# Routing two of three token tiles as their logits come, in a one-core mixer and mixture-of-experts step

## The chip, the core and the metric

The kernel runs as one program on one NeuronCore of a Trainium2 chip. The metric is device microseconds for one execution. The engines are TensorE (PE), VectorE (DVE), ScalarE (ACT), GpSimd (POOL) and SyncE (SP, which only issues DMAs here). Each engine runs its own instruction list in order; they wait for each other through semaphores.

## What is computed

One decoder layer for 320 token rows (256 of a prompt, 64 new samples), in fp32: a mixer, then a two-level mixture of experts over 32 experts, then a gated per-layer embedding. The part that the change touches is the routing and the start of the expert work:

```python
def hier_moe(x, w_rg, b_rg, w_re, b_re, w_eg, w_eu, w_ed):
    g_logits = (x @ w_rg + b_rg).astype(jnp.float32)
    g_prob = jax.nn.softmax(g_logits, axis=-1)
    _, g_idx = lax.top_k(g_logits, 1)
    e_logits = (x @ w_re + b_re).astype(jnp.float32).reshape(N, N_EXPERT_GROUPS, EXPERTS_PER_GROUP)
    e_sel = jnp.take_along_axis(e_logits, g_idx[:, :, None], axis=1)[:, 0]
    e_val, e_idx = lax.top_k(e_sel, TOP_K_INNER)
    e_w = jax.nn.softmax(e_val, axis=-1) * jnp.take_along_axis(g_prob, g_idx, axis=1)
    ...
    for e in range(N_EXPERTS):
        h = jax.nn.silu(x @ w_eg[e]) * (x @ w_eu[e])
        out = out + combine[:, e:e + 1] * (h @ w_ed[e]).astype(jnp.float32)
...
    gate = jax.nn.sigmoid((rmsnorm(h, g_ple) @ w_ple_gate).astype(jnp.float32))
    h = h + ((p @ w_ple).astype(jnp.float32) * gate).astype(h.dtype)
```

## The kernel before, in words

The 320 rows are three tiles of 128, 128 and 64 rows. All order is written out by hand: each engine has one block of code, and `then_inc` and `wait_ge` on named semaphores tie them together. An instruction that waits holds everything behind it on its engine.

**Mixer and routing.** PE multiplies by `w_out` tile by tile (L846), turns the rows (`turn_h`) and makes the router's logits (`logits`, L863). DVE adds (`add_mixed`), normalises, copies the turned rows (`copy_turned`) and reads the logits. When the logits of all three tiles are there, DVE does the top-1 group and the top-2 experts for all tiles together (L1525 to L1553) and signals `memb_s`. PE then counts, with nine small matmuls (L893, L896), which place each row has in its expert's list, and signals `pos_s`. DVE makes `place` and `place_b` from it, compares them with slot numbers (`choose`), and PE turns that into row numbers (`pick_slots`, L907). The numbers for the first pair of experts come first (`first_slots`, `pick_slots(q, 0)`); POOL gathers those rows (`gather_rows`), PE turns them (`turn_x`), and the numbers for all pairs follow (`choose(1, PAIRS)`, `pick_slots(q, 1)`, `all_slots`).

**Embedding products.** `ple_product(n)`, n = 0 to 5, multiplies the 256-wide embedding of tile n // 2 by one half of `w_ple` (L882), and ACT copies the result out (`copy_ple`, L1139). They stand in PE's list between the steps of the routing.

**Experts.** The 32 experts are 16 pairs, one pair a round. A pair's six 2 MB weight matrices stream through a ring of six slots, and each slot is two units (u = 0 to 11). For a unit ACT rounds the raw weights to fp32r (`high`, L1183), DVE subtracts to get the low part (`low`, L1656), and PE multiplies by both (L935, L936; the last block of an odd unit by the raw weights, L938). SP loads a slot again when PE has finished its second unit (`load_slots`). The rows themselves are split the same way: ACT makes `xz` and the high part of `xr` (`high_x`, L1145, L1148), DVE the low part (`low_x`, L1628, semaphore `xr_ready`). PE starts a round's first unit when `xr_ready` and that unit's `lo_ready` are there. In the first round units 4 and 5 do not exist, `turn_weights` (three transposes) stands in front of unit 2, and unit 6 follows unit 3. ACT's copy of the gate and up products (`copy_gu`, L1191) waits for unit 1 and unit 3.

ACT's list at this place is: the row scale L1130, two exponentials (L1132 and L1134, for the weights of the chosen experts; they wait for `ex_in` and `ex2_in` from DVE), then `high(0)`, and from there the list shown below. The two signals are set here:

```python
            V.tensor_tensor(grp_x, grp[:, :, 0:NG], bc(top[:, :, 0:1], NG), ALU.subtract).then_inc(ex_in, 1)
...
            V.tensor_tensor(m_t, top[:, :, 1:2], top[:, :, 0:1], ALU.subtract).then_inc(ex2_in, 1)
```

Of the kernel before, what the change touches and what calls it, by code (L numbers as in the profile page):

```python
# [92 lines left out]
def build(nc, x_prompt, x_sample, state_pool, p_prompt, p_sample, g_mix, w_in, w_pool, pool_scale,  # L93
# [4 lines left out]
    with ctx:  # L98
# [50 lines left out]
        with ExitStack() as mixer:  # L149
# [12 lines left out]
            sa("spacer", [P, 36 + NG * NS])  # L162
# [92 lines left out]
        ext_flat = ext[:, :, :].rearrange("p g n -> p (g n)")  # L255
        taken = [432]
# [451 lines left out]
        def _(pe):  # L708
# [147 lines left out]
            def logits(t):  # L856
# [3 lines left out]
                if t == TILES - 1:  # L860
                    pe.wait_ge(lg_f, t)
# [11 lines left out]
            def ple_product(n):  # L873
# [6 lines left out]
                need(pe, ple_f, n - 1 if n > 3 else 0)  # L880
# [10 lines left out]
            for t in range(TILES):  # L891
                for c in range(t + 1):
                    mm(ps[:, PLACES, t * NE:(t + 1) * NE], before if c == t else ones_b, memb[:, c, :],  # L893
                       start=c == 0, stop=c == t)
            for c in range(TILES):
                last = mm(ps[:, PLACES, TILES * NE:(TILES + 1) * NE], ones_b, memb[:, c, :],  # L896
                          start=c == 0, stop=c == TILES - 1)
            last.then_inc(pos_s, 1)

            def pick_slots(q, n):  # L900

                bank, pairs_n = ((FIRST_IDX, 1), (IDX, PAIRS))[n]
                pe.wait_ge(sel_r, 2 * q + n + 1)
                for i in range(pairs_n):
                    for t in range(TILES):
                        both = sel[:, t, 2 * i:2 * i + 2, :].rearrange("p e s -> p (e s)")
                        last = mm(ps[:, bank, 3 * i:3 * i + 3], both, tok[:, t, :],  # L907
                                  start=t == 0, stop=t == TILES - 1)
                last.then_inc(idx_s, 1)
# [42 lines left out]
            def step(n, i, q, first, last):  # L952
# [4 lines left out]
                for u in range(UNITS):  # L957
# [10 lines left out]
                    if isinstance(n, int) and n == 0 and u == 2:  # L968
                        turn_weights()
# [96 lines left out]
        def _(act):  # L1066
# [69 lines left out]
            def copy_ple(n):  # L1136
                t, half = n // 2, n % 2
                act.wait_ge(ple_s, n + 1)
                acti(ple[0:ROWS[t], t, half * BLOCK:(half + 1) * BLOCK], ps[0:ROWS[t], ple_bank[n], :],  # L1139
# [59 lines left out]
            def step(n, i, q, first, last):  # L1199
# [12 lines left out]
                if isinstance(n, int) and n == 0:  # L1212
# [5 lines left out]
                    high(1)  # L1218
                    copy_ple(2)
                    copy_ple(3)  # L1220
                    high(2)
                    copy_ple(4)
                    act.wait_ge(pads, 1)
                    high_x(n)
                    high(3)
                    copy_ple(5)
# [88 lines left out]
        def _(dve):  # L1315
# [171 lines left out]
            def read_logits(t):  # L1487
                dve.wait_ge(lg_s, t + 1)
                r = ROWS[t]
                V.scalar_tensor_tensor(out=lg_all[0:r, t, :],  # L1490
                                       in0=ps[0:r, LOGIT_ROWS, t * (NG + NE):(t + 1) * (NG + NE)],
                                       scalar=stat[0:r, 11, t:t + 1], in1=b_row[0:r, :],
                                       op0=ALU.mult, op1=ALU.add).then_inc(lg_f, 1)

            for t in range(TILES - 1):
# [7 lines left out]
            dve.wait_ge(b_in, 32)  # L1503
            dve.wait_ge(lg_s, TILES - 1)
            for t in range(TILES - 1):
                read_logits(t)
            link(V.memset(lg_all[:, TILES - 1, :], 0.0))
            link(V.memset(grp[:, :, NG:8], -BIG))
# [4 lines left out]
            read_logits(TILES - 1)  # L1513
            dve.wait_ge(lg_f, TILES)

            def bc(a, n):
                return a.to_broadcast([P, TILES, n])

            def groups(a):
# [347 lines left out]
```

## Time and profile before

| what | value |
|---|---|
| median of 3 runs | 672.87 us (672.44 to 673.28) |
| profiled execution, its own time | 671.81 us |
| its span, first to last instruction | 669.6 us |
| mean granted TensorE clock | 0.992 |
| busy share of the span: PE, DVE, ACT, POOL | 96%, 82%, 72%, 21% |
| HBM traffic over the span | 369 GB/s |

The profiled execution took 2.2 us outside its span, and it was 1.06 us faster than the median. Busy shares are means over stages that are bound by different things: the routing and the first round lie at about 113 to 173 us, the rounds of the experts follow until about 610 us.

### The profile page before, as it was taken

The numbers are of one execution on the slowest core, as the hardware profiler recorded it, in microseconds if no ns is written. First come the engines' busy times: TensorE is split into PE (matmuls) and PEld (weight loads), VectorE is DVE, ScalarE is ACT, GpSimd is POOL, SyncE is SP. The second block draws the span as 40 slices with busy tenths as digits, with TensorE's granted clock in tenths as the row PEclk, the third lists the DMA queues.
The fourth block names the chain that finished last, engine by engine and source line by source line (L and its number), as shares of the span: only waits on it lengthen the run. The fifth ranks groups of instructions, "written<-read, shape, count | busy, mean of one in ns | idle before, by whom it ended". The sixth has DMA issues, their size and how long they took to land.

```text
span 669.6 us, 8763 instructions
## 1 busy us (share of the span) xinstructions
PE 645.5 (96%) x2861; PEld 452.0 (67%) x2861; DVE 548.2 (82%) x580; ACT 482.3 (72%) x458; POOL 140.0 (21%) x149
## 2 busy tenths in 40 slices
PE   9999999799999999999999999999999999998995
PEld 4567554367777777777777777677777777776442
DVE  3258123789999999999999999999999998997644
ACT  3210201659999998999999898889889888983443
POOL 4000000213151331314133140412313131410000
PEclk9999999899999999999999999999999999998998
DMA  9987933489899999999999999999999999978301
GB/s 294 388 279 311 396 128 146 167 310 361 348 405 410 430 427 427 426 429 425 428 427 430 423 428 429 426 428 428 429 426 427 429 428 428 425 323 299 151 17 63
DMA packets 32337, 237.71 MB, mean 355 GB/s; under 512 B 8924, under 2 KB 10268, under 8 KB 19509
## 3 DMA queue, kind: packets, MB, share of 16 engines
q1 hardware_dynamic: 26589, 231.33, 84.4%
q0 software_dynamic: 4624, 5.08, 2.2%
q10 hardware_dynamic: 1104, 1.05, 0.5%
q8 instruction: 11, 0.18, 0.1%
q14 instruction: 9, 0.07, 0.0%
HBM read 233.14 MB, written 14.17 MB: 369 GB/s over the span
## 4 chain that ended last, share of the span: by engine, by line
PE 65%; DMA 12%; DVE 11%; issue 6%; ACT 4%; DVEq 0%; POOL 0%; POOLq 0%; ACTq 0%; SPq 0%
PE ps L935 14%; PE ps L936 13%; DMA ring<-in_w_eu_dram 9%; DVE ring_low L1656 8%; PE ps L938 7%; PE ps L846 5%; PE ps L1047 5%; PE ps L949 5%; DMA ring<-in_w_eg_dram 3%; ACT hi L1183 3%; PE ps L713 3%; PE ps L752 3%; PE ps L759 3%; PE ps L746 3%; PE ps L882 1%
## 5 line engine op out<-in xcount | busy, mean ns | idle before, releaser
L1656 DVE TENSOR_TENSOR ring_low<-ring,hi 128x1536 fp32r<-128x1536 f32 (+1 forms) x189 | 373.7, 2018 | 14.8 <-ACT hi L1183 14.2
L1183 ACT ACTIVATE hi<-ring 128x1536 fp32r<-128x1536 f32 (+1 forms) x189 | 316.0, 1699 | 39.3 <-PE ps L936 11.7
L935 PE MATMUL ps<-hi,xr 128*128 128x512 f32 x444 | 189.8, 428 | 1.2 <-DVE ring_low L1656 1.2
L936 PE MATMUL ps<-ring_low,xr 128*128 128x512 f32 x441 | 172.8, 392 | 0.0
L654 POOL DMA_INDIRECT moe_rows<-yo,cur x30 | 57.4, 1913 | 295.2 <-DVE yo L1636 295.2
L935 PE MATMUL ps<-hi,hr 128*128 128x512 f32 x224 | 94.0, 420 | 7.9 <-DVE hr L1667 5.9
L935 PEld LDWEIGHTS ps<-hi,xr 128*128 128x128 f32 x444 | 83.4, 188 | 27.1 <-issue 8.0
L936 PEld LDWEIGHTS ps<-ring_low,xr 128*128 128x128 f32 x441 | 83.1, 188 | 22.9 <-issue 7.2
L936 PE MATMUL ps<-ring_low,hr 128*128 128x512 f32 x224 | 88.6, 396 | 0.0
L1191 ACT ACTIVATE gu<-ps 128x512 f32<-128x512 f32 x64 | 70.4, 1100 | 3.9 <-PE ps L938 3.9
L949 PEld LDWEIGHTS ps<-fold,gu 128*128 128x128 f32 x512 | 61.6, 192 | 16.5 <-issue 11.8
L938 PE MATMUL ps<-ring,xz 128*128 128x512 f32 x126 | 64.3, 592 | 0.0
L935 PEld LDWEIGHTS ps<-hi,hr 128*128 128x128 f32 x224 | 42.5, 190 | 27.3 <-DVE ring_low L1656 9.6
L949 PE MATMUL ps<-fold,gu 128*128 128x48 f32 x512 | 60.8, 272 | 0.1
L936 PEld LDWEIGHTS ps<-ring_low,hr 128*128 128x128 f32 x224 | 42.7, 191 | 9.4 <-issue 0.8
L636 POOL DMA_INDIRECT xg<-hn_rows,cur x17 | 34.0, 2002 | 23.1 <-POOL cur L628 14.0
L1636 DVE TENSOR_TENSOR yo<-ps,yo 64x1024 f32<-64x1024 f32 x30 | 36.6, 1219 | 0.5
L846 PE MATMUL ps<-ring,mixT 128*128 128x512 f32 (+1 forms) x96 | 35.5, 596 | 0.0
L1047 PE MATMUL ps<-ring,nT 128*128 128x512 f32 (+1 forms) x96 | 35.1, 595 | 0.0
L938 PE MATMUL ps<-ring,h 128*128 128x512 f32 x64 | 32.6, 591 | 0.0
L1166 ACT ACTIVATE yo<-ps 64x1024 f32<-64x1024 f32 x30 | 30.6, 1021 | 0.7
L938 PEld LDWEIGHTS ps<-ring,xz 128*128 128x128 f32 x126 | 23.7, 188 | 5.4
(246 smaller groups left out, 546.4 us busy)
## 6 DMA issues: line engine op xcount, KB each, us to landing
ring<-in_w_eu_dram SPq DMA_DIRECT2D x32, 2048.0 KB, 17.3
ring<-in_w_eg_dram SPq DMA_DIRECT2D x31, 2048.0 KB, 16.2
ring<-in_w_ed_dram SPq DMA_DIRECT2D x31, 2048.0 KB, 18.0
ring<-in_w_in_dram SPq DMA_DIRECT2D x2, 2048.0 KB, 18.2
ring<-in_w_out_dram SPq DMA_DIRECT2D x2, 2048.0 KB, 22.2
ring<-in_w_ple_gate_dram SPq DMA_DIRECT2D x2, 2048.0 KB, 12.4
moe_rows<-xg SPq DMA_DIRECT2D x1, 2560.0 KB, 8.6
more_rows<-xg SPq DMA_DIRECT2D x1, 2560.0 KB, 15.4
```

What stands on the lines that cost most here:

```text
L636: nc.gpsimd.indirect_dma_start(xg[:, :], None, hn_rows, bass.IndirectOffsetOnAxis(cur[:, 0:1].bitcast(U32), 0), bounds_check=NT - 1, oob_i ...
L654: nc.gpsimd.indirect_dma_start(rows, bass.IndirectOffsetOnAxis(cur[0:SLOTS, 1 + e:2 + e].bitcast(U32), 0), yo[mine, :], None, bounds_check ...
L846: last = mm(ps[at_half(t, half), h_bank[t] + half, :], mixT[:, k, t * P:t * P + r], w, start=k == 0, stop=k == KC - 1)
L935: mm(out, parts, hi(n, u)[:, cut], start=begin, stop=False)
L936: done = mm(out, parts, lo(n, u)[:, cut], start=False, stop=end)
L938: done = mm(out, z, raw(n, u)[:, cut], start=begin, stop=end)
L949: done = mm(p_t[:, c, j, :], gu[:, c, j, :], fold[:, :], start=True, stop=True)
L1047: done = mm(ps[at_half(t, half), 2 * t + half, :], nT[:, k, t * P:t * P + r], w, start=k == 0, stop=k == KC - 1)
L1183: acti(hi(n, u), raw(n, u)[:, 0:split(u)], ACT.Copy).then_inc(hi_ready, counted(u, first, last))
L1191: acti(gu[:, c, :, :].rearrange("p j q -> p q j"), p_gu[:, c, :].rearrange("p (q j) -> p q j", j=4), ACT.Copy).then_inc(gu_copied, 1)
L1636: V.tensor_tensor(y, out[mine, :, :], y, ALU.add).then_inc(y_added, 1)
L1656: V.tensor_tensor(lo(n, u), raw(n, u)[:, 0:split(u)], hi(n, u).bitcast(F32), ALU.subtract).then_inc(lo_ready, counted(u, first, last))
```

## The change

DVE routes tile 0 completely and tile 1 up to its masked expert logits as soon as their logits are there (`route_group`, `route_expert`), and finishes tile 1 behind `add_mixed(2)`; only tile 2 is routed behind the last logits. PE counts tiles 0 and 1 ahead of two products (0 and 1) and tile 2 behind them; the products 4 and 5 become one block that works on both halves of the output partitions (`ple_last_product`) and waits for four copies. The first pair's selection has its own small tile (`first_sel`, in the unused `spacer`). `grp_x`, `m_t` (with `ex_in` and `ex2_in`), `tok`, `oh2` and `place_b` are made behind the first row numbers, and `pick_slots(q, 1)` moves behind unit 0. On DVE `low(0)` stands ahead of `choose`, which is now over all pairs, and `low(2)` ahead of `all_slots`; on ACT `high(2)` stands ahead of the copies 2 and 3.

```diff
@@ PE
-                if t == TILES - 1:
-                    pe.wait_ge(lg_f, t)
+                need(pe, lg_f, t)
...
-            for n in range(3):
-                ple_product(n)
-
-            pe.wait_ge(memb_s, 1)
+            def ple_last_product():
+
+                t = TILES - 1
+                pe.wait_ge(ple_f, 2 * t)
+                for k in range(2):
+                    for half in range(2):
+                        done = mm(ps[at_half(t, half), ple_bank[2 * t + half], :], pT[:, k, t * P:t * P + NS],
+                                  w_ple_sb[:, k, half * BLOCK:(half + 1) * BLOCK], start=k == 0, stop=k == 1)
+                done.then_inc(ple_s, 2)
...
             pe.wait_ge(const_s, 4)
...
+            pe.wait_ge(memb_s, TILES - 1)
+            count_members(0)
+            count_members(1)
+            ple_product(0)
+            ple_product(1)
+            pe.wait_ge(memb_s, TILES)
+            count_members(2)
+            count_members(TILES).then_inc(pos_s, 1)
...
+                    if isinstance(n, int) and n == 0 and u == 1:
+                        pick_slots(q, 1)
+                    if isinstance(n, int) and n == 0 and u == 3:
                         turn_weights()
...
                 pick_slots(q, 0)
                 if isinstance(q, int):
+                    ple_product(2)
                     ple_product(3)
-                    ple_product(4)
                     pe.wait_ge(most_r, 1)
                 turn_x(q * ROUNDS)
-                pick_slots(q, 1)
                 if isinstance(q, int):
-                    ple_product(5)
+                    ple_last_product()
+                else:
+                    pick_slots(q, 1)
@@ DVE
+            def route_group(t):
+
                 dve.wait_ge(lg_s, t + 1)
                 r = ROWS[t]
...
+                last.then_inc(lg_f, 1)
+                dve.wait_ge(lg_f, t + 1)
+                link(V.max(out=group_top[:, t, :], in_=grp[:, t, :]))
+                link(V.max_index(g_u[:, t, :], group_top[:, t, :], grp[:, t, :]))
+                link(V.tensor_copy(g_n[:, t, 0:1], g_u[:, t, 0:1]))
...
+            def route_expert(t):
+
+                r = ROWS[t]
+                link(V.max(out=top[:, t, :], in_=em[:, t, :]))
+                link(V.max_index(top_u[:, t, :], top[:, t, :], em[:, t, :]))
+                link(V.tensor_copy(top_n[:, t, 0:2], top_u[:, t, 0:2]))
+                link(V.tensor_scalar(oh1[:, t, :], e_row[:, :], top_n[:, t, 0:1], None, ALU.is_equal))
+                V.scalar_tensor_tensor(out=memb[0:r, t, :], in0=e_row[0:r, :], scalar=top_n[0:r, t, 1:2],
+                                       in1=oh1[0:r, t, :], op0=ALU.is_equal, op1=ALU.add).then_inc(memb_s, 1)
...
                 copy_turned(t)
...
+                route_group(t)
+                if t == 0:
+                    route_expert(t)
             add_mixed(TILES - 1)
+            route_expert(TILES - 2)
             copy_turned(TILES - 1)
             inverse_root(TILES - 1).then_inc(rinv_s, 1)
             dve.wait_ge(rinv_s, 1)
...
+            route_group(TILES - 1)
+            route_expert(TILES - 1)
+            dve.wait_ge(memb_s, TILES)
...
             dve.wait_ge(pos_s, 1)
...
+            link(V.tensor_tensor(first_place.rearrange("p (t e) d -> p t e d", t=TILES),
+                                 tmp[:, :, 0:2].unsqueeze(3).to_broadcast([P, TILES, 2, 2]),
+                                 places[:, :, 0:2].unsqueeze(3).to_broadcast([P, TILES, 2, 2]), ALU.add))
...
             first_slots(0, link)
 
+            V.tensor_tensor(place[:, :, :], tmp, places, ALU.add)
             link(V.tensor_reduce(m_1[:, 0, :], ps[:, PLACES, TILES * NE:(TILES + 1) * NE], AX.X, ALU.max))
             V.tensor_copy(most[:, :], m_1[:, 0, :]).then_inc(most_r, 1)
             dve.wait_ge(most_r, 1)
+            numbers = e_row[:, :].unsqueeze(1).to_broadcast([P, TILES, NE])
+            V.tensor_tensor(grp_x, grp[:, :, 0:NG], bc(group_top[:, :, 0:1], NG), ALU.subtract).then_inc(ex_in, 1)
+            V.tensor_tensor(m_t, top[:, :, 1:2], top[:, :, 0:1], ALU.subtract).then_inc(ex2_in, 1)
...
-                    choose(1, PAIRS)
                     low(0)
+                    choose(0, PAIRS)
                     low_x(0)
-                    low(1)
+                    low(1, 2)
                     all_slots(0, link)
                     place_weights()
-                    low(2)
```

Three places in the engines' lists carry what follows. The first is ACT's list from the exponentials to the sixth unit's rounding. Before the change (`win` holds the routing's small tiles, `hi` the rounded weights, `ple` the copied embedding products, `xz` and `xr` the split rows):

```order
L1132 ACTIVATE win<-win 128x12
L1134 ACTIVATE win<-win 128x3
L1183 ACTIVATE hi<-ring 128x2048
L1139 ACTIVATE ple<-ps 128x512 x2
L1183 ACTIVATE hi<-ring 128x1536
L1139 ACTIVATE ple<-ps 128x512 x2
L1183 ACTIVATE hi<-ring 128x2048
L1139 ACTIVATE ple<-ps 64x512
L1145 ACTIVATE xz<-ps 128x2x48
L1148 ACTIVATE xr<-ps 128x8x48 x2
L1183 ACTIVATE hi<-ring 128x1536
```

The same place of ACT's list after the change:

```order
L1153 ACTIVATE win<-win 128x12
L1155 ACTIVATE win<-win 128x3
L1204 ACTIVATE hi<-ring 128x2048
L1160 ACTIVATE ple<-ps 128x512 x2
L1204 ACTIVATE hi<-ring 128x1536
L1204 ACTIVATE hi<-ring 128x2048
L1160 ACTIVATE ple<-ps 128x512 x2
L1166 ACTIVATE xz<-ps 128x2x48
L1169 ACTIVATE xr<-ps 128x8x48 x2
L1204 ACTIVATE hi<-ring 128x1536
L1160 ACTIVATE ple<-ps 64x512 x2
```

The two exponentials are still the first entries, ahead of all roundings; the third rounding has moved ahead of the copies 2 and 3, and the copy of product 4 behind the split of the rows.

The second is PE's list from the last logits to the first unit of the experts. Before:

```order
L863 MATMUL ps<-rt,nT 64x36 x8
L882 MATMUL ps<-w_ple_sb,ple 128x512 x6
L893 MATMUL ps<-win 128x32 x6
L896 MATMUL ps<-win 128x32 x3
L907 MATMUL ps<-tok,win 128x3 x3
L882 MATMUL ps<-w_ple_sb,ple 128x512 x2
L882 MATMUL ps<-w_ple_sb,ple 64x512 x2
L713 MATMUL ps<-ident,xg 128x112 x8
L907 MATMUL ps<-tok,win 128x3 x48
L882 MATMUL ps<-w_ple_sb,ple 64x512 x2
L935 MATMUL ps<-hi,xr 128x512
```

After:

```order
L867 MATMUL ps<-rt,nT 64x36 x8
L902 MATMUL ps<-win 128x32 x3
L885 MATMUL ps<-w_ple_sb,ple 128x512 x4
L902 MATMUL ps<-win 128x32 x6
L925 MATMUL ps<-tok,spacer 128x2 x3
L885 MATMUL ps<-w_ple_sb,ple 128x512 x4
L718 MATMUL ps<-ident,xg 128x112 x8
L895 MATMUL ps<-w_ple_sb,ple 64x512 x4
L953 MATMUL ps<-hi,xr 128x512
```

One product (two matmuls) has left the place ahead of the last counts, three counts have moved ahead of the products, and the 48 picks have left the place ahead of the first unit; they stand behind its eight matmuls now.

The third is DVE's list behind the first row numbers, from the number for `most` on. Before:

```order
L1599 CAST most<-win 128x1
L1602 TENSOR_REDUCE win<-win 128x3
L1604 TENSOR_SCALAR win<-win 128x3
L1605 TENSOR_TENSOR win<-win 128x3
L1606 RECIPROCAL cw<-win 128x3
L1607 TENSOR_TENSOR cw<-cw,win 128x3
L1568 TENSOR_TENSOR win<-win 128x1920 x3
L1656 TENSOR_TENSOR ring_low<-ring,hi 128x2048
L1628 TENSOR_TENSOR xr<-ps,xr 128x8x48 x2
L1656 TENSOR_TENSOR ring_low<-ring,hi 128x1536
```

After, from the instruction behind `most` on:

```order
L1630 TENSOR_TENSOR win<-win 128x12
L1631 TENSOR_TENSOR win<-win 128x3
L1632 CAST tok<-win 128x3
L1633 TENSOR_TENSOR win<-e_row,win 128x96
L1595 CAST win<-place 128x192
L1636 TENSOR_REDUCE win<-win 128x3
L1638 TENSOR_SCALAR win<-win 128x3
L1639 TENSOR_TENSOR win<-win 128x3
L1640 RECIPROCAL cw<-win 128x3
L1641 TENSOR_TENSOR cw<-cw,win 128x3
L1690 TENSOR_TENSOR ring_low<-ring,hi 128x2048
L1589 TENSOR_TENSOR win<-win 128x2048 x3
```

The first two rows are the instructions that set `ex_in` and `ex2_in`; they stood ahead of the wait for the counts before. The low part of unit 0 has moved ahead of the wide selection, which has grown from 1920 to 2048 columns.

## Rows read from the trace of the kernel before

**Rows 1.** Windows of the whole core: stretch, busy us, TensorE clock, DMA share, GB/s.

```profile
147.02:172.85 25.83, 25.09 (x120) 18.95 (x118) 23.10 (x19) 25.75 (x23) 7.08 (x5) 1.00 0.93 367
172.00:176.00 4.00, 3.34 (x13) 2.12 (x12) 4.00 (x3) 4.00 (x5) 0.00 (x0) 1.00 0.61 156
176.00:400.00 224.00, 224.00 (x1062) 173.60 (x1061) 221.48 (x170) 206.58 (x180) 65.34 (x46) 1.00 1.01 424
```

**Rows 2.** Timeline of SP's DMA queue, second round: start, us, instruction.

```profile
172.85 0.33 SPq L461 DMA_DIRECT2D ring<-in_w_eu_dram  x1
```

**Rows 3.** Timeline of PE, from the last logits to unit 2.

```profile
119.51 6.96 PE L882 MATMUL ps<-w_ple_sb,ple 128*128 128x512 f32 x12
...
127.94 0.23 PE L907 MATMUL ps<-tok,win 128*128 128x3 bf16 x3 [1.24 <-DVE win L1568]
...
133.36 0.96 PE L713 MATMUL ps<-ident,xg 112*128 112x112 f32 x8 [1.51 <-DMA xg<-hn_rows,cur]
134.15 1.34 PE L907 MATMUL ps<-tok,win 128*128 128x3 bf16 x48
135.43 1.93 PE L882 MATMUL ps<-w_ple_sb,ple 128*64 128x512 f32 x4
137.29 0.50 PE L935 MATMUL ps<-hi,xr 128*128 128x512 f32 x1
...
141.51 0.58 PE L713 MATMUL ps<-ident,win 128*128 128x128 f32 x3
142.59 0.50 PE L935 MATMUL ps<-hi,xr 128*128 128x512 f32 x1 [0.50 <-DVE ring_low L1656]
```

**Rows 4.** Timeline of DVE, from the mixer's last tiles to the split of the rows.

```profile
104.76 1.22 DVE L1467 TENSOR_TENSOR h<-h,ps 128x1024 f32<-128x1024 f32 x1 [9.15 <-PE ps L846]
...
115.15 0.68 DVE L1471 TENSOR_TENSOR h<-h,ps 64x512 f32<-64x512 f32 x1 [1.29 <-PE ps L846]
...
117.62 0.69 DVE L1485 COPY nT<-ps 128x512 f32<-128x512 f32 x1 [1.19 <-PE ps L713]
...
126.80 0.25 DVE L1560 TENSOR_TENSOR place<-win,ps 128x96 f32<-128x96 f32 x1 [1.97 <-PE ps L896]
...
128.20 0.16 DVE L1579 TENSOR_SCALAR win<-ps 128x1 f32<-128x1 f32 x1 [0.32 <-PE ps L907]
128.40 0.16 DVE L1580 TENSOR_TENSOR cur<-win,ps 128x1 int32<-128x1 f32 x1
...
129.88 3.30 DVE L1568 TENSOR_TENSOR win<-win 128x1920 bf16<-128x1920 bf16 x3
133.10 2.29 DVE L1656 TENSOR_TENSOR ring_low<-ring,hi 128x2048 fp32r<-128x2048 f32 x1
135.46 1.02 DVE L1628 TENSOR_TENSOR xr<-ps,xr 128x384 fp32r<-128x384 f32 x2
136.40 1.75 DVE L1656 TENSOR_TENSOR ring_low<-ring,hi 128x1536 fp32r<-128x1536 f32 x1
```

**Rows 5.** Timeline of ACT, from the second exponential to the copy behind unit 3.

```profile
123.43 0.20 ACT L1134 ACTIVATE win<-win 128x3 f32<-128x3 f32 x1 [1.85 <-DVE win L1548]
123.54 1.89 ACT L1183 ACTIVATE hi<-ring 128x2048 fp32r<-128x2048 f32 x1
...
126.43 1.48 ACT L1183 ACTIVATE hi<-ring 128x1536 fp32r<-128x1536 f32 x1
...
134.41 0.25 ACT L1145 ACTIVATE xz<-ps 128x96 f32<-128x96 f32 x1 [1.52 <-PE ps L713]
...
147.02 1.11 ACT L1191 ACTIVATE gu<-ps 128x512 f32<-128x512 f32 x1 [3.38 <-PE ps L938]
```

**Rows 6.** Windows of the whole core, three stretches by the granted clock.

```profile
115.03:119.20 4.17, 1.93 (x23) 1.79 (x23) 2.18 (x5) 2.23 (x5) 2.36 (x1) 1.00 0.62 263
119.20:122.60 3.40, 3.40 (x9) 1.75 (x8) 2.62 (x21) 2.35 (x3) 0.42 (x2) 0.51 0.41 92
...
610.90:614.10 3.20, 2.98 (x7) 2.41 (x8) 3.20 (x5) 0.19 (x1) 0.00 (x0) 0.50 0.96 397
```

More of the change, by code:

```diff
@@ L884, in ple_product, with count_members @@
                 done.then_inc(ple_s, 1)
-            for n in range(3):
-                ple_product(n)
-            pe.wait_ge(memb_s, 1)
-            pe.wait_ge(const_s, 4)
[L891 to L898, printed above, removed]
+            def ple_last_product():
[6 more added lines that the diff above has]
+                done.then_inc(ple_s, 2)
+            def count_members(t):
+                for c in range(min(t + 1, TILES)):
+                    last = mm(ps[:, PLACES, t * NE:(t + 1) * NE], before if c == t else ones_b, memb[:, c, :],
+                              start=c == 0, stop=c == min(t, TILES - 1))
+                return last
+            pe.wait_ge(const_s, 4)
+            pe.wait_ge(memb_s, TILES - 1)
[6 more added lines that the diff above has]
+            count_members(TILES).then_inc(pos_s, 1)
             def pick_slots(q, n):
@@ L905, in pick_slots @@
                     for t in range(TILES):
-                        both = sel[:, t, 2 * i:2 * i + 2, :].rearrange("p e s -> p (e s)")
-                        last = mm(ps[:, bank, 3 * i:3 * i + 3], both, tok[:, t, :],
-                                  start=t == 0, stop=t == TILES - 1)
+                        both = sel[:, t, 2 * i:2 * i + 2, :]
+                        if isinstance(q, int) and n == 0:
+                            both = first_sel[:, 2 * t:2 * t + 2, :]
+                        last = mm(ps[:, bank, 3 * i:3 * i + 2 + n], both.rearrange("p e s -> p (e s)"),
+                                  tok[:, t, 0:2 + n], start=t == 0, stop=t == TILES - 1)
                 last.then_inc(idx_s, 1)
@@ L1138, in copy_ple @@
                 act.wait_ge(ple_s, n + 1)
[L1139 removed]
+                acti(ple[0:ROWS[t], t, half * BLOCK:(half + 1) * BLOCK], ps[at_half(t, half), ple_bank[n], :],
                      ACT.Copy).then_inc(ple_f, 1)
@@ L1218, in step @@
                     high(1)
+                    high(2)
                     copy_ple(2)
                     copy_ple(3)
-                    high(2)
-                    copy_ple(4)
                     act.wait_ge(pads, 1)
@@ L1527, in _ @@
-            for t in range(TILES):
-                last = V.max(out=top[:, t, :], in_=grp[:, t, :])
-            link(last)
-            for t in range(TILES):
-                last = V.max_index(g_u[:, t, :], top[:, t, :], grp[:, t, :])
-            link(last)
-            V.tensor_tensor(grp_x, grp[:, :, 0:NG], bc(top[:, :, 0:1], NG), ALU.subtract).then_inc(ex_in, 1)
-            link(V.tensor_copy(g_n, g_u))
-            link(V.tensor_tensor(pen, numbers[:, :, 0:NG], bc(g_n[:, :, 0:1], NG), ALU.is_equal))
@@ L1537, in _ @@
-            link(V.tensor_scalar(pen, pen, -1.0, BIG, ALU.add, ALU.mult))
-            for t in range(TILES):
-                last = V.tensor_tensor(groups(em)[:, t], groups(le)[:, t],
-                                       pen[:, t, :].unsqueeze(2).to_broadcast([P, NG, NE // NG]), ALU.add)
-            link(last)
-            for t in range(TILES):
-                last = V.max(out=top[:, t, :], in_=em[:, t, :])
-            link(last)
-            for t in range(TILES):
-                last = V.max_index(top_u[:, t, :], top[:, t, :], em[:, t, :])
@@ L1563, in choose, with choose_first @@
+            def choose_first():
+                n, two = 2 * TILES, HALF // 2
+                V.tensor_tensor(first_sel.rearrange("p a (s d) -> p a s d", d=2),
+                                slot_no.rearrange("p (s d) -> p s d", d=2).unsqueeze(1).to_broadcast([P, n, two, 2]),
+                                first_place.unsqueeze(2).to_broadcast([P, n, two, 2]), ALU.is_equal).then_inc(sel_r, 1)
             def choose(a, b):
```

73 lines of the change are left out of this document (36 added, 37 removed).

## The prediction

> **What bounds the kernel now.** I read the windows of the whole core first, then the DMA queue, then the timelines of the engines that wait there. From 176 to 400 us the DMA share is 1.01 and PE is busy throughout; later rounds go at the pace of that stream [rows 1]. A change in the opening is therefore worth what it moves the point from which the stream no longer runs dry. From 172 to 176 us the share is still 0.61 [rows 1]: the queue has nothing until SP issues the next load at 172.85, and that load waits for PE's unit 3 of the second round [rows 2]. The reader should then go back from there. From 147.02 to 172.85 ACT is busy for 25.75 of 25.83 us and PE for 25.09 [rows 1], so nothing in that stretch can absorb a delay. The stretch begins where ACT, after an idle 3.38 us, gets unit 3 of the first round from PE [rows 5]. So one number decides: when PE has done unit 3 of the first round. What moves ahead of it and is made up for before it costs or brings nothing.
>
> Before that point the order is: PE is late with the counts (DVE idles 1.97 us for them at 126.80), the first row numbers follow at 128.40, the gathered rows reach PE at 133.36, 48 picks and one more product stand ahead of unit 0, which starts at 137.29 [rows 3, 4]. ACT waits twice in this stretch, so it is not the bound there: it begins the first rounding at 123.54 and has to wait 1.52 us for the turned rows at 134.41 [rows 5].
>
> **The change part by part.** Times after the change are estimates, counted from the profiled execution.
>
> *Routing tiles 0 and 1 early.* Tile 0's instructions stand ahead of an addition for which DVE idled 9.15 us. Tile 1's first half, nine short instructions, falls into the 1.29 us idle at 115.15 together with the reading of its logits that was there anyway, and its second half, five, into the 1.19 us idle at 117.62 [rows 4]. Dependent instructions of this size follow each other at 0.20 us (128.20 to 128.40 [rows 4]), so five with a load fill about 1.1 of the 1.19. I cost this at nothing; without the cover the last logits would come up to 1 us later. The shorter chain for tile 2 ends before PE is ready, so it gives nothing by itself.
>
> *Counts.* One product leaves the place ahead of them. At full clock a product takes 1.86 us until PE begins the next work (135.43 to 137.29 [rows 3]); three small counts now stand ahead of the products, which I put at 0.1. The first use of the counts moves from 126.80 to 125.05: **-1.75**.
>
> *First row numbers.* Before, 1.60 us lie between that use and `cur` (126.80 to 128.40 [rows 4]). After: `first_place` 0.20, one comparison over 384 columns 0.36 (a fifth of the 1.10 that 1920 columns take [rows 4], and 0.14 for the start), 0.06 to PE, 0.26 back (127.94 to 128.20 [rows 3, 4]), 0.20: 1.08 us. **-0.52**; `cur` starts at 126.13, and the gathered rows reach PE at 133.36 - 2.27 = 131.1.
>
> *The exponentials.* This is where I expect the gain to go. ACT's second exponential waits for DVE [rows 5], and everything on ACT stands behind it. Its input is now made behind `cur` and three more instructions (0.2 each): 126.75, done at 127.0 with the second one. The exponential and the 0.11 to the first rounding (123.43 to 123.54 [rows 5]) put `high(0)` at **127.2, 3.7 us later than before**. Behind it ACT has the first rounding with two copies (2.89, 123.54 to 126.43), the second (1.48), the third with two copies (2.89 again), and the split of the rows until DVE takes it (1.05, 134.41 to 135.46) [rows 4, 5]: 8.31 us, without a pause, to 135.5. DVE's `low_x` takes 1.02 [rows 4], so unit 0 starts at **136.55 against 137.29**. The 2.27 us gained at the gather have shrunk to 0.74, since the rows lie on PE from 131.1 on and wait for ACT. DVE is just ahead: `low(0)` 129.1 to 131.4, the selection 3.30 x 2048 / 1920 = 3.5 to 134.9 [rows 4]. The last product block waits for four copies, done at 127.2 + 7.26 = 134.5, and takes one block's 1.86 (both halves at once; 3.7 if they do not run side by side): 136.3.
>
> *Picks behind unit 0.* They take 1.34 us [rows 3] and stood ahead of it before, in the shade of nothing. Units 0 and 1 took 4.22 (137.29 to 141.51 [rows 3]), so after the change PE comes to unit 2 at 136.55 + 4.22 + 1.34 = 142.1, against 142.59 before, when it waited 0.50 for its low part [rows 3]. That low part is now early: 136.45 + 1.75 + 2.29 = 140.5 [rows 4]. But the three transposes (0.58 [rows 3]), which lay in that wait, now come behind unit 2: **unit 3 begins 0.1 later than before**. DVE needs 2.15 us for the row numbers and weights (142.59 - 138.15 - 2.29) and 1.75 for unit 3's low part: 144.4, when PE asks at about 144.5. No wait, and no reserve either. Sum so far: **+0.1 us**, with 0.5 either way for the hand-overs.
>
> *The clock.* PE ran at half clock, 1.2 GHz (0.51), from 119.2 to 122.6, after a stretch of 4.17 us in which it was busy for 1.93; from 610.9 to 614.1 it was at 0.50 again [rows 6]. After the change PE has nothing dense from 129.5 (products 2 and 3, two blocks behind the pick at 125.67) to 134.5, five us with 0.96 of transposes in the middle. Before, its pauses there were 1.51 us at most [rows 3], with no fall. So I expect a half-clock stretch as long as the 3.4 us of the row. It costs half of what of it lies on work of the path, which starts at 134.5: nothing if it is over by then, 1.7 if it lies wholly on it, less the 0.25 by which the last block ends ahead of unit 0. I take **+0.7**, a little under the middle.
>
> The Trainium skill ("TensorE: Matmul & The Clock Gate", section Terms) puts the penalty of throttled time at that time multiplied by the share of clock pulses held back. For 3.4 us at half clock that is, as an estimate, 1.7 us, and by that rule the sum would be 0.1 + 1.7 = 1.8 us; the trace agrees at 119.2, where twelve records stand back to back on the path and take 6.96 us [rows 3], against 2 x 1.86 x 1.5 = 5.6 at full clock; no row of before shows the price where PE also waits.
>
> Sum: +0.8 us on the profiled execution's 671.81 (span 669.6), 672.6. The median of the runs shown is 1.06 above that execution, so the forecast is 672.87 + 0.8 = **673.7**. About 0.2%, 1.35 us, is what a measurement of this kernel can tell from no change.
>
> **The rivals.** *The opening's gain is kept* (faster). If ACT is not in the way, unit 0 starts 2.27 us earlier at the most, less the 1.34 - 0.50 that picks and transposes take in their new places: 1.4 us, 671.5, and 670.6 if the picks too fall into a wait. For it: the gather is earlier, and ACT idled 1.52 and 3.38 us before unit 3's copy [rows 5]. Against it: it needs `high(0)` by about 125.3, 1.9 us before DVE can set its signal. It decides from there.
>
> *ACT's delay is all there is, the clock stays* (no change): +0.1 with 0.5 either way, 672.4 to 673.5. For it: transposes lie in the sparse stretch, and pauses up to 1.51 us brought no fall. Against it: the clock fell after 4.17 us with 1.93 of work in them [rows 6].
>
> *Half clock on path work throughout* (slower): one stretch wholly behind 134.5 gives 1.7 + 0.1, 674.7; if PE's half-used first stretch does not bring the clock back, a second one adds up to 1.7, 676.3. The skill's rule above gives the first of these.
>
> *The change does nothing*, because the stream sets the time anyway. Against it: the stream ran dry at 172 [rows 1], so a shift there is a shift of the end.
>
> **How the numbers follow.** Forecast (half clock on part of the path, 673.2 to 674.5) 0.38; clock stays 0.24; long or double half clock 0.16; gain kept, wholly or in part, 0.18; the rest to either side 0.04. The likeliest one's own range is 673.0 to 674.6. Slower by over 0.2%, above 674.2: a third of the forecast and all of the long one, 0.28. Faster, below 671.5: the gain kept and half the rest, 0.20. Same: 0.52. The range from 671.2 to 675.7 leaves out the best of the gain kept and the double stretch, some 2 in 10.
>
> **What would show it.** The first use of the counts near 125.05, the gathered rows on PE near 131.1; ACT idle for over 5 us ahead of its first exponential and without a pause from 127.2 to 135.5; PE idle from about 132 to 134.5; a clock near 0.5 between 132 and 138; unit 0 near 136.6 to 137.6; the copy behind unit 3 at 147.1 to 148; the load at 172.85 by the same shift. I am wrong if ACT's first rounding starts before 126, if the clock stays at 1.00 and unit 3 still comes late (then DVE holds it), or if unit 3 moves and the end does not.

## The result and the profile after

The changed kernel takes 677.24 us (median of 5 runs, 677.08 to 679.62), the kernel before 672.44 beside it: a ratio of 1.0077, 95% interval 1.0062 to 1.0092. It is 4.8 us slower; forecast were 673.7, and 671.2 to 675.7 as the range. The profiled execution took 677.08 us with a span of 674.9, 5.3 more than before. Line numbers of after are 3 to 34 above those of before.

Windows of the whole core, with the columns of [rows 1]. The first answers to the stretch without slack, the next two are the stretches at half clock (0.50, 1.2 GHz):

```profile
151.97:177.81 25.84, 25.10 (x120) 18.95 (x118) 23.11 (x19) 25.75 (x23) 7.07 (x5) 1.00 0.95 379
118.90:125.30 6.40, 5.40 (x23) 3.37 (x24) 3.80 (x20) 2.63 (x3) 0.42 (x2) 0.50 0.45 113
135.90:142.30 6.40, 5.32 (x12) 2.19 (x13) 6.04 (x6) 4.87 (x10) 0.00 (x0) 0.50 0.64 271
```

Timeline of SP's DMA queue, the load that [rows 2] showed at 172.85:

```profile
177.81 0.33 SPq L466 DMA_DIRECT2D ring<-in_w_eu_dram  x1
```

Timeline of PE, to be laid beside [rows 3]:

```profile
119.90 1.92 PE L867 MATMUL ps<-rt,nT 128*64 128x36 f32 x16 [2.55 <-DVE nT L1506]
121.75 0.26 PE L902 MATMUL ps<-win 128*128 128x32 bf16 x3
121.85 5.54 PE L885 MATMUL ps<-w_ple_sb,ple 128*128 128x512 f32 x8
...
133.58 0.96 PE L718 MATMUL ps<-ident,xg 112*128 112x112 f32 x8 [1.55 <-DMA xg<-hn_rows,cur]
136.98 3.68 PE L895 MATMUL ps<-w_ple_sb,ple 128*64 128x512 f32 x8 [2.44 <-ACT ple L1160]
140.59 0.80 PE L953 MATMUL ps<-hi,xr 128*128 128x512 f32 x1
...
143.51 1.35 PE L925 MATMUL ps<-tok,win 128*128 128x3 bf16 x48
...
149.43 0.50 PE L953 MATMUL ps<-hi,xr 128*128 128x512 f32 x1
```

Timeline of DVE, beside [rows 4]:

```profile
114.92 0.68 DVE L1492 TENSOR_TENSOR h<-h,ps 64x512 f32<-64x512 f32 x1 [0.41 <-PE ps L851]
...
116.42 0.18 DVE L1538 FIND_INDEX8 win<-win 128x8 uint32<-128x32 f32 x1
116.64 2.04 DVE L1539 CAST win<-win 128x2 f32<-128x2 uint32 x1
...
119.16 0.68 DVE L1506 COPY nT<-ps 128x512 f32<-128x512 f32 x1
...
124.02 0.17 DVE L1539 CAST win<-win 128x2 f32<-128x2 uint32 x1
...
127.64 0.17 DVE L1573 TENSOR_TENSOR spacer<-win,ps 128x12 bf16<-128x12 f32 x1 [2.65 <-PE ps L902]
...
128.72 0.15 DVE L1607 TENSOR_TENSOR cur<-win,ps 128x1 int32<-128x1 f32 x1
...
137.86 1.02 DVE L1662 TENSOR_TENSOR xr<-ps,xr 128x384 fp32r<-128x384 f32 x2 [0.36 <-ACT xr L1169]
```

Timeline of ACT, beside [rows 5], and the POOL row that matters below:

```profile
129.57 0.21 ACT L1153 ACTIVATE win<-win 128x12 f32<-128x12 f32 x1 [6.71 <-DVE win L1630]
129.78 1.89 ACT L1204 ACTIVATE hi<-ring 128x2048 fp32r<-128x2048 f32 x1
...
136.93 0.90 ACT L1169 ACTIVATE xr<-ps 128x384 fp32r<-128x384 f32 x2
...
151.98 1.11 ACT L1212 ACTIVATE gu<-ps 128x512 f32<-128x512 f32 x1 [0.93 <-PE ps L956]
```

```profile
116.28 2.37 POOL L684 TENSOR_TENSOR perm<-h,g_row 64x1024 f32<-64x1024 f32 x1 [52.93 <-DVE h L1494]
```

Read from the end. The load went from 172.85 to 177.81 and the copy behind unit 3 from 147.02 to 151.98: both by 4.96, and ACT is again busy for 25.75 us in between. So nearly all of the span's 5.3 us was lost ahead of unit 3, where the forecast had said that it would be decided. Going back from there: unit 0 at 140.59 stands behind products that took 3.68 us at half clock; these waited 2.44 us for ACT's copies; ACT sat idle for 6.71 us until its first exponential; DVE made that exponential's input behind the counts; and the counts came at 127.64, not at 125.05, since the last logits started at 119.90. At the head of this chain stands a CAST of two columns that took 2.04 us. The same CAST for tile 2 took 0.17 at 124.02.

### The profile page after: what moved, and what is told of

Read it like the earlier page. It is cut to its first block, busy times and chain, and to the rows that moved or that the text cites. A ratio compares the mean times of both kernels' runs of the same rounds, so it can differ in the third digit from the quotient of the medians.

```text
span 674.9 us, 8774 instructions
## 1 busy us (share of the span) xinstructions
PE 647.8 (96%) x2861; PEld 453.3 (67%) x2861; DVE 553.4 (82%) x591; ACT 482.0 (71%) x458; POOL 139.2 (21%) x149
## 3 DMA queue, kind: packets, MB, share of 16 engines
q10 hardware_dynamic: 1104, 1.05, 0.5%
## 4 chain that ended last, share of the span: by engine, by line
PE 68%; DMA 12%; DVE 9%; issue 5%; ACT 5%; DVEq 0%; POOL 0%; ACTq 0%; SPq 0%; POOLq 0%
PE ps L953 15%; PE ps L954 14%; DMA ring<-in_w_eu_dram 9%; PE ps L956 7%; DVE ring_low L1690 6%; PE ps L967 5%; PE ps L851 5%; PE ps L1068 5%; ACT hi L1204 3%; DMA ring<-in_w_eg_dram 3%; PE ps L757 3%; PE ps L764 3%; PE ps L751 3%; PE ps L718 3%; PE ps L731 1%
```

## The experiments

**The theories.** (1) Three delays in one chain: the CAST, held up by GpSimd's product, makes the logits late; the exponentials' inputs, made behind the counts, hold ACT's roundings and copies; PE is left without work in between and falls to half clock for the products and unit 0. (2) As rivals: ACT's lateness alone is the cause; or the late logits and the clock are, and ACT had room.

The profiled executions start this stage at times up to 1.6 us apart, so the last three columns of the table are us from DVE's addition for tile 2 (114.92 after, 115.15 before [rows 4]). Times are medians; each ratio is against runs of the kernel before on the same chip (medians 672.44 to 672.86). The text subtracts medians; with the chips' own medians that far apart, a few tenths between two experiments mean nothing.

| kernel | time, us | ratio, 95% interval | first use of counts | unit 0 | copy behind unit 3 |
|---|---|---|---|---|---|
| before | 672.4 to 672.9 | 1 | 11.65 | 22.14 | 31.87 |
| after | 677.24 | 1.0077 (1.0062 to 1.0092) | 12.72 | 25.67 | 37.06 |
| e1: exponentials early | 672.75 | 1.0001 (0.9988 to 1.0014) | 13.05 | 23.05 | 33.45 |
| e2: tile 1's half later | 674.54 | 1.0030 (1.0018 to 1.0042) | 11.54 | 24.20 | 34.62 |
| e3: idle products | 674.26 | 1.0026 (1.0014 to 1.0039) | 12.45 | 23.84 | 34.26 |
| e4: before, exponentials late | 676.94 | 1.0067 (1.0046 to 1.0087) | 13.23 | 27.93 | 37.64 |
| f1: e1 and e2 | 671.36 | 0.9984 (0.9974 to 0.9993) | 11.36 | 21.37 | 31.77 |
| f2: GpSimd's product waits | 674.81 | 1.0033 (1.0019 to 1.0048) | 11.50 | 24.09 | 34.53 |
| f6: f1, weights early | 674.66 | 1.0025 (1.0015 to 1.0035) | 11.77 | 24.04 | 34.60 |
| f7: f6, five idle products | 675.23 | 1.0030 (1.0017 to 1.0043) | 11.32 | 24.48 | 35.25 |
| g1: f1, two idle products | 669.18 | 0.9954 (0.9936 to 0.9972) | 8.93 | 18.93 | 29.32 |
| g2: before, two idle products | 670.15 | 0.9977 (0.9962 to 0.9992) | 10.01 | 20.65 | 30.37 |

**e1, the exponentials' inputs ahead of the wait.**

```diff
+            V.tensor_tensor(grp_x, ...).then_inc(ex_in, 1)
+            V.tensor_tensor(m_t, ...).then_inc(ex2_in, 1)
+            V.tensor_copy(tok[:, :, 2:3], top_n[:, :, 1:2])
+            V.tensor_tensor(oh2, ...)
             dve.wait_ge(pos_s, 1)
...
-            V.tensor_tensor(grp_x, ...).then_inc(ex_in, 1)
-            V.tensor_tensor(m_t, ...).then_inc(ex2_in, 1)
-            V.tensor_copy(tok[:, :, 2:3], top_n[:, :, 1:2])
-            V.tensor_tensor(oh2, ...)
```

> The changed kernel, with VectorE's inputs of the two exponentials (and the two small rows beside them) made ahead of its wait for the counts instead of behind the first use of them. Theory 1 (ScalarE's roundings are held behind exponentials whose inputs come 2.1 us behind the late counts, and all that follows to unit 3 hangs on them): the first rounding starts at about 125.6 us instead of 129.78, the copies that the last projection product reads are ready some 4 us earlier, its products run at the full clock, unit 0 starts at 136.5 to 137.5 instead of 140.59, and the time is 672.3 to 673.7 us (-3.5 to -4.9). Theory 2 (the late last logits, held by the CAST of 2.04 us, and the half clock behind them set the end): ScalarE is early, TensorE is not, unit 0 stays above 139.5 and the time falls by less than 1 us.

672.75 us, 4.5 less than after. Timeline of ACT, of PE and of DVE:

```profile
126.18 1.89 ACT L1204 ACTIVATE hi<-ring 128x2048 fp32r<-128x2048 f32 x1
```

```profile
135.58 1.94 PE L895 MATMUL ps<-w_ple_sb,ple 128*64 128x512 f32 x8
138.71 0.47 PE L953 MATMUL ps<-hi,xr 128*128 128x512 f32 x1 [1.19 <-issue]
```

```profile
137.59 1.01 DVE L1663 TENSOR_TENSOR xr<-ps,xr 128x384 fp32r<-128x384 f32 x2
```

The first rounding starts 3.6 us earlier although this run's stage started 0.74 later; the products follow the turned rows without a pause and take 1.94 us, and the second stretch of half clock is gone. Theory 1 holds for this part; the rival that ACT had room falls. The 4.5 us so contain what that half clock cost. Unit 0 came at 138.71, which is 137.97 counted as in after (expected were 136.5 to 137.5): PE idles 1.19 us behind its last product until DVE has made the low part of the rows, which stands behind the first low part of the weights and the wide selection.

**e2, tile 1's second half behind the copy.**

```diff
-            route_expert(TILES - 2)
             copy_turned(TILES - 1)
             inverse_root(TILES - 1).then_inc(rinv_s, 1)
+            route_expert(TILES - 2)
```

> The changed kernel, with tile 1's second half of routing placed on VectorE behind the copy of tile 2's turned block instead of ahead of it. Theory 1 with its part of the late logits: the CAST takes about 0.2 us instead of 2.04 where GpSimd's product no longer runs beside it, tile 2's logits start at about 118.2 instead of 119.90, the counts are first used about 1.5 us earlier, and everything behind follows by it: 1.5 to 2.5 us off (674.7 to 675.7). Rival (TensorE's time at half clock only moves with it, or ScalarE has another releaser): logits earlier, but unit 3 at the same time, 0 to 0.5 us off.

674.54 us, 2.7 less. Timeline of DVE; GpSimd's product runs from 115.79 to 118.16 here:

```profile
116.89 0.69 DVE L1506 COPY nT<-ps 128x512 f32<-128x512 f32 x1 [1.19 <-PE ps L718]
117.50 0.14 DVE L1341 TENSOR_SCALAR stat<-stat 64x1 f32<-64x1 f32 x1
...
118.48 0.17 DVE L1539 CAST win<-win 128x2 f32<-128x2 uint32 x1
```

The copy from PSUM and the single column run beside the product without delay; the CAST, now behind it, takes 0.17. The counts are first used 1.18 us earlier. The time falls a little more than the 1.5 to 2.5 us expected: the copy behind unit 3 comes 2.44 us earlier, since the second stretch of half clock ends sooner as well, and unit 0's eight matmuls take 1.95 us against 2.92.

**e3, idle products in PE's pause.**

```diff
                     ple_product(3)
+                    keep_warm(1, 7)
                     pe.wait_ge(most_r, 1)
                 turn_x(q * ROUNDS)
                 if isinstance(q, int):
+                    keep_warm(3, 7)
                     ple_last_product()
```

> The changed kernel, with four idle 128x512 products into a bank that nobody reads, one ahead of turning the gathered rows and three behind it, ahead of the last projection products. Theory 1 with the half clock as a part of the cost: the granted clock stays at 1.00 over 136 to 142 us, the last projection products take 1.9 instead of 3.68 us, unit 0 starts at about 138.9 instead of 140.59 and the time falls by 1.7 to 2.5 us (674.7 to 675.5). Rival (ScalarE's copies and VectorE's low parts set unit 0 to unit 3, TensorE's clock does not): clock as above, time within 0.5 us of the changed kernel's.

674.26 us, 3.0 less. The window, and the products in PE's timeline:

```profile
133.00:140.00 7.00, 7.00 (x30) 3.54 (x29) 6.64 (x8) 6.98 (x11) 0.00 (x0) 1.00 0.83 300
```

```profile
136.35 1.94 PE L895 MATMUL ps<-w_ple_sb,ple 128*64 128x512 f32 x8
```

The clock stays at 1.00 (2.4 GHz), and unit 0 starts 1.83 us earlier, of which 0.27 were there at the counts; ACT's first rounding moved by 0.28. So the clock was a cost of its own, and the rival falls.

**e4, the kernel before with its exponentials late.** `group_top` keeps the group maximum, as in the changed kernel.

```diff
-            V.tensor_tensor(grp_x, ...).then_inc(ex_in, 1)
...
-            V.tensor_tensor(m_t, ...).then_inc(ex2_in, 1)
...
             dve.wait_ge(most_r, 1)
+            V.tensor_tensor(grp_x, ...).then_inc(ex_in, 1)
+            V.tensor_tensor(m_t, ...).then_inc(ex2_in, 1)
             dve.wait_ge(ge_s, 1)
```

> The kernel before, with one thing of the change alone: the inputs of the two exponentials are made on VectorE behind the running places and counts, not ahead of the wait for the counts. Theory 1 (ScalarE's order of exponentials ahead of roundings makes this the main cost): the first rounding starts at about 129 us instead of 123.6, the last projection product and unit 0 come 3 to 5 us later, and the time is 675.5 to 677 us. Rival (before the change ScalarE had several us to spare ahead of unit 0, and the cost of the change lies in the routing's new place): at most +0.5 us.

676.94 us, 4.3 more than before, from two instructions in another place. Timeline of ACT, and of PE, which waits for its copies:

```profile
129.75 0.21 ACT L1133 ACTIVATE win<-win 128x12 f32<-128x12 f32 x1 [9.30 <-DVE win L1600]
```

```profile
134.88 3.41 PE L883 MATMUL ps<-w_ple_sb,ple 128*64 128x512 f32 x4 [4.21 <-ACT ple L1140]
```

The table has the copy behind unit 3 later by 5.77 us, more than the medians' 4.3. Of that, 1.58 are there at the counts already, which the two instructions do not reach: PE's list up to there is that of before, but this execution's first stretch of half clock lasted 6.8 us, where the trace of before has 3.4.

**f1, both edits of e1 and e2.**

> The changed kernel with both earlier edits together: the exponentials' inputs ahead of the wait for the counts, and tile 1's second half of routing behind the copy of tile 2's turned block. Each alone took off 4.5 and 2.7 us. Theory 1 (both delays are real, but lie partly in the same chain: the early exponentials alone left the counts 1.5 us late): the two add up only by that 1.5 us, first use of the counts 1.5 us ahead of the early exponentials' run, and the time is 671.0 to 671.8 us, 0.9 to 1.6 us below the kernel before. Rival (VectorE's own row of work behind the counts, not their time, now sets unit 3): 672.5 us, nothing added to the early exponentials alone.

671.36 us, 1.5 below the kernel before. The early exponentials alone had left the counts late; with both, the counts are first used 1.69 us earlier than in e1, and the copy behind unit 3 follows by 1.68. The rival's "nothing added" is out, though unit 0 waits for DVE here as in e1 (1.22 us behind PE's last product): DVE's row behind the counts does stand on the path, and it moved with the counts.

**f2, GpSimd's product waits instead.**

```diff
                     pool.wait_ge(h_s, TILES)
+                    pool.wait_ge(memb_s, TILES - 1)
                     nc.gpsimd.tensor_tensor(hn_by_k[t], ...
```

> The changed kernel, VectorE's order untouched, with GpSimd's product of tile 2's rows made to wait for tile 1's second half of routing, so that the two don't run side by side. Theory 1 (the CAST lasted 2.04 us because that product was running): the CAST takes about 0.17 us in its place, tile 2's logits start 1.5 us earlier than in the changed kernel, and the time is that of the run with the second half moved, 674.3 to 675.3 us. Rival (the CAST is slow at this place for another reason, its operands or what stands ahead of it): it stays at 2 us and the time at 677.

674.81 us, 2.4 less than after, and its ratio lies within e2's interval. Timeline of DVE, and of POOL:

```profile
115.98 0.17 DVE L1540 CAST win<-win 128x2 f32<-128x2 uint32 x1
```

```profile
116.86 2.35 POOL L685 TENSOR_TENSOR perm<-h,g_row 64x1024 f32<-64x1024 f32 x1 [54.17 <-DVE win L1542]
```

DVE's order is that of the changed kernel, and the CAST takes 0.17 us. It was the product that held it.

**f3, the CAST over three columns.**

```diff
-                link(V.tensor_copy(top_n[:, t, 0:2], top_u[:, t, 0:2]))
+                link(V.tensor_copy(top_n[:, t, 0:3], top_u[:, t, 0:3]))
```

> The changed kernel with the CAST ahead of the one-hot made over three columns instead of two; the third is read by nobody. 
One run, 676.09 us. Timeline of DVE:

```profile
115.86 2.04 DVE L1539 CAST win<-win 128x3 f32<-128x3 uint32 x1
```

The expectation missed: an odd width waits as long. Its rival does not hold either, since FIND_INDEX8 over 32 columns (116.42 after) and the single column of e2 did not wait. Which forms wait is taken up at the end.

**f6, the weights in the wait for the counts too.** The five instructions from `s_g` to `cw[:, 1, :]` move ahead of `dve.wait_ge(pos_s, 1)`, behind e1's four.

> Both earlier edits together, and the five small instructions that make the rows' weights from the exponentials moved into VectorE's wait for the counts as well (about 1.2 us of work that now stands ahead of the low part of unit 0). Theory (behind the counts VectorE is busy without a pause up to unit 3's low part, so its row is the bound there): a further 0.8 to 1.2 us below the run with both edits, 670.0 to 671.0 us. Rival (TensorE or the gathered rows set unit 0 by then): no change against the run with both edits.

A miss, and the wrong way: 674.66 us, 3.3 more than f1. The gather on POOL and the low part on DVE, first of f6, then of f1:

```profile
128.96 3.06 POOL L641 DMA_INDIRECT xg<-hn_rows,cur  x1 [8.39 <-issue]
```

```profile
128.68 2.29 DVE L1692 TENSOR_TENSOR ring_low<-ring,hi 128x2048 fp32r<-128x2048 f32 x1
```

```profile
127.79 1.17 POOL L641 DMA_INDIRECT xg<-hn_rows,cur  x1 [7.47 <-issue]
```

```profile
128.78 2.29 DVE L1691 TENSOR_TENSOR ring_low<-ring,hi 128x2048 fp32r<-128x2048 f32 x1
```

In f1 the small instructions last nearly as long as the gather, and the low part starts 0.18 us before it ends. In f6 the low part starts first, by 0.28 us; the gather ends 1.05 us behind it, 1.9 us longer than in f1, the rows are late on PE, and the clock falls there again. Neither theory of the expectation had this.

**f7, five idle products around tile 2's turning, on top of f6.**

> The run before it in this call, with three idle 128x512 products ahead of turning tile 2's block and two between that and its logits, in TensorE's two pauses there, into a bank that nobody reads. Theory on the clock (the stretch of half clock that begins at about 118 us in every run follows on the sparse work around 114 to 118 us): the clock stays at 1.00 up to the counts, logits, projection products and counts take 3 us less, the counts are first used 2 to 3 us earlier, and the time falls by a further 1 to 2.5 us, to 668 to 669.5. Rival (the idle products delay the turned block, or the clock falls in any case): within 0.5 us of the run without them, or above it.

675.23 us: the clock stays at 1.00 until 134 us, so the theory on the clock holds, but the five products (about 0.95 us each) stand in pauses of 1.45 and 0.78 us and delay the logits by about 2.3 us, and f6's late gather (3.06 us again) is in it too. Of the gain 0.45 us are left at the counts. The time came out as the rival had it, above f6's.

**g1, f1 with two idle products, and g2, the kernel before with the same two.**

```diff
+            keep_warm(1, 6)
             turn_h(2)
+            mm(ps[:, 6, 0:3 * P], ident[:, :], ..., start=True, stop=True)
             logits(2)
```

> The run with both earlier edits (671.4 us), with one idle 128x512 product ahead of turning tile 2's block and one 128x384 product between that and its logits, into a bank that nobody reads. The earlier try with five products of 0.95 us each put 4.8 us into pauses of 1.45 and 0.78 us. Theory on the clock (the half clock from 117.4 to 124 us follows on the pauses ahead of it, and stretches logits, two projection products and counts by some 3 us): the clock stays at 1.00 up to the counts, these are first used 1.5 to 2.5 us earlier than in the run with both edits, unit 3 follows, and the time is 669.0 to 670.0 us. Rival (a stretch of half clock comes later instead, or the idle products delay the logits by as much as they give): 671 to 672 us.

> The kernel before with the same two idle products. If the half clock behind 117 us costs the kernel before as well, its counts come 1 to 2.5 us earlier and its time falls to 670.5 to 672 us; if ScalarE or the row numbers set its unit 0, it stays within 0.5 us of 672.7. Either way it says how much of a gain with the idle products belongs to the changed order and how much to the clock alone.

g1 takes 669.18 us, 3.3 below the kernel before, and beats both kernels; g2 takes 670.15, 2.3 below. Window of g1 over the stretch in which the clock was at half at least in part in every kernel without idle products there:

```profile
117.00:124.00 7.00, 6.40 (x37) 3.80 (x38) 4.99 (x28) 3.94 (x7) 2.68 (x3) 1.00 0.48 149
```

So by the medians the clock is worth 2.2 to 2.3 us to either order, by the ratios 1.5 to 2.0; and the changed order, with the CAST and the exponentials mended, 1.0 to 1.5. The two products don't hold the clock in every run: in three of g2's ten the mean granted clock was 0.992, as in the profile of before, and they took 671.9 to 672.7 us; in the other seven it was 0.995 or more, and they took 669.1 to 670.3.

## Why the prediction was wrong

**What bounds it: right.** The load and the copy moved by the same 4.96 us, and the end by 5.3.

**Routing tiles 0 and 1 early: the first step that failed.** It was costed at nothing, five dependent instructions at 0.20 us in an idle 1.19 us. The sentence named the price of a lost cover, up to 1 us, but not what could take it away. The work ran beside GpSimd's product, and one CAST waited until that ended: the last logits started at 119.90, against 118.36 in the timeline of before, 1.54 us later, or 1.77 counted from DVE's addition. The cover of 1.19 us was there [rows 4]; the product that ran in it does not appear in the forecast.

**Counts: -1.75 forecast, +0.84 measured** (126.80 to 127.64), so 2.59 late. Counted from DVE's addition it is 2.82: 12.72 measured, 9.90 forecast (125.05 - 115.15). By e2 1.18 of that is the CAST. The other 1.64 was not isolated, but it fits the half clock, which lay on logits, two products and counts (5.54 us for products that take 3.67 at full clock in g1): the forecast counted from 126.80 and so took over a first stretch of 3.4 us from the trace of before, while in after and e2 it lasted 6.8, and 3.4 us more at half clock are 1.7 us, as an estimate. That the first stretch could last longer stands nowhere in the forecast.

**First row numbers and exponentials: right in size.** From first use to `cur` 1.08 us, as forecast; to the first rounding 2.14 (2.15); ACT's work from there until DVE takes the rows 8.08 (8.31). The step "this is where I expect the gain to go" holds: with the inputs early (e1) 4.5 us come back. But since the inputs hung on the counts, the counts' error passed on in full.

**Picks and transposes behind unit 0: right.** The forecast put unit 0 to unit 3 at 0.84 us longer than before; measured are 1.66. Of these 0.99 are unit 0's eight matmuls, which took 2.92 us, mostly at half clock, against 1.93 in e1; the other 0.67 are what e1 shows at full clock (10.40 us from unit 0 to the copy, 9.73 before), 0.17 less than forecast.

**The clock: right in kind, the term mis-sized.** +0.7 was taken for one stretch of 3.4 us, partly on the path. The stretch lasted 6.4 us and more, and some 5.3 of it lay on the path, from 136.98 on: it cost 1.71 on the last products and 0.99 on unit 0, 2.7 in all. e3 gets 3.0 back with idle products alone, 0.3 of it at the counts. The last block's 3.68 us are its length at half clock, not the 3.7 that the forecast gave for halves one behind the other: at full clock it takes 1.94 (e1, e3). The rival "long or double half clock" had named 674.7 to 676.3 and a chance of 0.16; 677.24 lies above it, since the counts were late as well.

The sum closes: 0.1 forecast without the clock, 2.59 for the counts, -0.24 on ACT's chain, -0.17 from unit 0 to unit 3, 1.71 and 0.99 for the clock make 4.98, and 4.96 were measured. None of the three signs of being wrong that the prediction named at its end came; what failed lay ahead of them. The parts share one chain, so undoing them singly gives 4.5, 2.7 and 3.0, more than there was to lose.

The trace of before is one execution, 0.6 to 1.1 us below its medians, and its first stretch of half clock was 3.4 us; in all kernels without idle products at that place it was at least 6.4. How usual the short one is, the granted clocks of its other runs tell: beside f1, 13 of 26 had a mean of 0.989 or 0.990 and took 673.3 us on average, ten had 0.992 to 0.994 and took 672.4. A further 3.4 us at half clock lower the mean by 0.0025, as an estimate (3.4 x 0.5 / 670), so about half of them are likely to have had the longer one; e4, the same up to the counts but for two small instructions, had it. The forecast rested on one trace of the shorter kind.

## What to carry to other kernels

Work that is put into an engine's idle time must be checked against what the other engines do in that time, not only against the length of the gap: here five small instructions fitted the gap by their length, and one of them could not run beside GpSimd's product. An instruction that feeds the first entry of another engine's list belongs ahead of any wait that it doesn't need, since that whole list hangs on it. And where TensorE has short pauses ahead of dense work, idle products that fit the pauses can be worth more than a better order: here 1.1 and 0.9 us in pauses of 1.45 and 0.78 us left the logits where they were, and five of 0.95 us delayed them by 2.3.

## What the runs showed of the hardware

**A CAST of two columns waited for GpSimd's product**: 2.04 us beside it, 0.17 in the same place without it (f2). It began 0.36 us behind the product and ended 0.03 us behind the product's end; three columns waited just so (f3). MAX8 and FIND_INDEX8, a copy out of PSUM and a TENSOR_SCALAR over one column did not wait beside the same product (after, e2). The Trainium skill ("SBUF — State Buffer", section "Who interferes with whom") says that VectorE and GpSimd share a port pair, that copies, casts and TENSOR_SCALAR can enter a mode that takes both ports, and that whoever comes second waits for the whole instruction. The trace agrees, with the 0.03 us above. The Trainium skill's condition for that mode ("VectorE: DVE Perf Modes", section "What auto-detection actually checks") has outer dimensions even or equal in source and result. Three columns on both sides are equal, and f3 waited, so the error in its expectation was to take odd for exempt.

**A gather lasted 1.17 us where it began first, and 3.06 where a wide subtraction had begun 0.28 us before it** (f1 and f6; f7 as f6). A wide instruction beside it is not enough to hold it: in the kernel before, the wide selection began 0.27 us behind the gather (129.88 [rows 4]), and the gather took 1.17 all the same. That the order of starting decides is likely but not shown, since the selection works on bf16 and the subtraction on fp32. Timeline of POOL, before:

```profile
129.61 1.17 POOL L636 DMA_INDIRECT xg<-hn_rows,cur  x1 [9.11 <-issue]
```

The second gathers of the same code, which begin while a wide subtraction runs, took 2.46 to 3.01 in before, after and all experiments. In f6 the gather ended 1.05 us behind the end of the subtraction that had begun first, the second one of after 0.94 behind it (147.32 + 2.46 against 147.09 + 1.75). The Trainium skill ("SBUF — State Buffer", section "Who interferes with whom") has a VectorE instruction with two SBUF inputs contend with a GpSimd instruction that reads SBUF. f6 agrees, by the 1.05 us; which part of the gather waits, no run here shows.

**Two idle products of 1.1 and 0.9 us kept the granted clock at 1.00** from 112 to 146 us in the profiled executions of g1 and g2; without them it had been at 0.50 for 3.4 us in before, and for 6.4 us and more in after and f1.
